# Gate projections of a hybrid layer computed in the state space stage and passed through DRAM

**Profiler page.** The page is one execution under the profiler, slowest core; times in us unless marked ns, Lnnn a source line. Parts: engine busy times, 40 slices in busy tenths (PEclk is TensorE's granted clock), DMA queues, the critical chain, the costliest instruction groups (busy, mean ns, idle before and its releaser), DMA issues.

```text
span 2461.6 us, 36621 instructions; the slowest of 8 cores (2447.9 to 2461.6 us)
## 1 busy us (share of the span) xinstructions
PE 1907.6 (77%) x11308; PEld 965.7 (39%) x11308; DVE 1333.2 (54%) x1549; ACT 1137.5 (46%) x1744; POOL 738.3 (30%) x811
## 2 busy tenths in 40 slices
PE   4588698798798567777778686877777658999996
PEld 1247356365365223333333333332333223444442
DVE  2232533524524457787878788787878640111126
ACT  4245635644544545555656556465556431111222
POOL 0030430430420305142332516160523323224424
PEclk9799999899899878788778788787788658999999
DMA  9220120210200331222313132222223047256316
GB/s 291 71 62 18 48 73 18 80 58 1 86 18 1 117 85 49 54 75 54 79 43 85 41 76 61 63 74 59 74 55 78 25 108 221 77 147 171 93 59 215
DMA packets 329586, 194.91 MB, mean 79 GB/s; under 512 B 142902, under 2 KB 316854, under 8 KB 329335
## 3 DMA queue, kind: packets, MB, share of 16 engines
q1 hardware_dynamic: 329400, 192.58, 27.9%
HBM read 165.53 MB, written 27.01 MB: 78 GB/s over the span
## 4 chain that ended last, share of the span: by engine, by line
PE 55%; DVE 13%; ACT 12%; issue 10%; DMA 4%; SPq 2%; POOL 2%; DVEq 1%; ACTq 1%; POOLq 0%
PE ps_all L1403 11%; PE ps_all L618 9%; PE ps_all L1764 8%; PE ps_all L1761 4%; PE ps_all L1454 4%; PE ps_all L1456 4%; PE ps_all L615 3%; DVE acc L1305 2%; DVE S L1318 2%; DVE S L1322 2%; PE ps_all L645 2%; ACT Dec L1217 2%; PE ps_all L195 1%; PE ps_all L1776 1%; PE ps_all L1415 1%
## 5 line engine op out<-in xcount | busy, mean ns | idle before, releaser
L1403 PE MATMUL ps_all<-hT,wbfS 128*128 128x512 bf16 (+1 forms) x1728 | 440.2, 406 | 18.6 <-ACT wbfS L1147 12.9
L1305 DVE SCALAR_TENSOR_TENSOR acc<-raw,vecs_s,acc 128x2308 f32<-128x2308 f32 (+1 forms) x128 | 349.8, 2733 | 5.1
L1544 POOL TENSOR_TENSOR tt<-tt,szT 128x512 f32<-128x512 f32 x64 | 128.2, 2024 | 623.0 <-DVE tt L1348 623.0
L1555 POOL TENSOR_TENSOR xw<-xs_tm,wall 128x256 bf16<-128x256 bf16 x272 | 254.5, 970 | 113.9 <-ACT xs_tm L1190 77.3
L1403 PEld LDWEIGHTS ps_all<-hT,wbfS 128*128 128x128 bf16 x1728 | 173.4, 106 | 229.6 <-issue 103.9
L618 PE MATMUL ps_all<-wbfR,hT 128*128 128x256 bf16 x2176 | 251.9, 277 | 8.6 <-DVE rt L563 8.6
L1764 PE MATMUL ps_all<-yb,wA 128*128 128x512 bf16 x1024 | 232.0, 380 | 0.0
L618 PEld LDWEIGHTS ps_all<-wbfR,hT 128*128 128x128 bf16 x2176 | 214.7, 99 | 42.3 <-issue 10.8
L1454 PE MATMUL ps_all<-negm_s,identb_s 128*128 128x512 bf16 x256 | 122.2, 477 | 121.5 <-ACT Dec L1217 71.6
L1217 ACT ACTIVATE Dec<-ps_all 128x1024 f32<-128x1024 f32 x128 | 130.9, 1023 | 172.9 <-PE ps_all L1456 144.6
L1331 DVE TENSOR_TENSOR Ms<-ps_all,Dec 128x1024 bf16<-128x1024 f32 x128 | 155.6, 1216 | 94.5 <-ACT Dec L1217 51.9
(11 more groups left out here) (173 smaller groups left out, 3102.8 us busy)
## 6 DMA issues: line engine op xcount, KB each, us to landing
Eb<-ec_scr SPq DMA_DIRECT2D x256, 128.0 KB, 6.4
wstR<-w_in SPq DMA_DIRECT2D x24, 1024.0 KB, 5.7
wstS<-w_in SPq DMA_DIRECT2D x48, 512.0 KB, 7.2
xt<-x SPq DMA_DIRECT2D x16, 512.0 KB, 13.9
wm<-w_mod SPq DMA_DIRECT2D x4, 2048.0 KB, 19.6
yrT_scr<-yT SPq DMA_DIRECT2D x32, 256.0 KB, 2.3
ysT_scr<-yo SPq DMA_DIRECT2D x64, 128.0 KB, 5.0
wstF<-w_ret_o SPq DMA_DIRECT2D x16, 512.0 KB, 4.4
```

What stands on the lines that cost most here:

```text
L1305: e.scalar_tensor_tensor(out=acc[:, lo:], in0=src, scalar=wk, in1=acc[:, lo:], op0=ALU.mult, op1=ALU.add).then_inc(s_tap, 1)
L1403: ins = e.matmul(bank(6 + (n - 1) % 2)[:, 0:cnt], lhsT=w[:, kc, :], rhs=hT[:, kc, t0:t0 + cnt], start=(kc == 0), stop=(kc == 7))
L1544: e.tensor_tensor(out=tt[k][:], in0=tt[k][:], in1=szT[:, k, b * 512:(b + 1) * 512], op=ALU.mult).then_inc(s_gz, 1)
L1555: ins = e.tensor_tensor(out=xw[:, n % 4, d, :].rearrange("p (h q) -> p h q", h=4), in0=xs_tm[g % 2][:, t, :].rearrange("p (h q) -> p h q", ...
```

**Starting point.**

| | before |
|---|---|
| time, median of 3 runs | 2470.58 us |
| profiled execution, its own time | 2463.54 us |
| its span on the slowest core (1) | 2461.6 us |
| PE / DVE / ACT / POOL busy | 77% / 54% / 46% / 30% |
| state space stage, about | 890 to 2010 us |
| output stage, about | 2020 to 2461 us |
| DMA over the span | 79 GB/s |

**Computes.**

```python
h_l = rmsnorm(x, p['norm_pre']) * (1.0 + scale_l) + shift_l            # (2048, 1024) per core
q_l, k_l, v_l, g_l, z_l, xbc_l, dt_l, gt_l = jnp.split(h_l @ p['w_in'], IN_OFFSETS, axis=-1)   # gt_l: (2048, 2048)
...
xbc = silu(dwconv_centred(xbc, ...))       # 5 taps; then split into xs, B, C for 8 groups
yl_f, _ = chunk_scan(...)                  # forward and backward scans over chunks
...
o_ret = (yr * silu(g_ret)) @ p['w_ret_o']
ys = (ys * silu(z)); ys = ys * rsqrt(mean(ys * ys over a group of 256) + EPS)
o_ssd = (ys * p['ssd_norm_w']) @ p['w_ssd_o']
g_r, g_s = jnp.split(gates, 2, axis=-1)
out_l = (sigmoid(g_r) * o_ret + sigmoid(g_s) * o_ssd) @ p['w_out']
x_new = x + gate_l * rmsnorm(out_l, p['norm_post'])
```

**Patch.** The 64 gate blocks (16 weight pieces x 4 token blocks) are computed in the state space stage: in each odd chunk of groups 0 to 6 (one or two weight pieces a group, 40 blocks in all), and 24 blocks over the 16 chunks of group 7. ScalarE copies each to a bf16 tile `gst`, a DMA stores it to `gT_scr`, and the output stage loads 512-column tiles of it into `gt` for the sigmoid; its product with 16 matmuls now turns over 4 banks. To fit, `wbf` has 4 tiles, `yo` shares the memory of `sq`, `CT` loses its context columns, and `onesb` is one column, broadcast.

```diff
-            wbf = [sb("wbfS%d" % i, [128, 8, 128], BF16, ph) for i in range(3)]
+            wbf = [sb("wbfS%d" % i, [128, 8, 128], BF16, ph) for i in range(4)]
+            gst = sb("gst", [128, 512], BF16, ph)
-            yo = [sb("yo%d" % k, [128, 512], BF16, ph) for k in range(2)]
+            yo = sq
+            GATES = [[0], [1, 2], [3], [4, 5], [6], [7, 8], [9], [10, 11, 12, 13, 14, 15]]
+            def slot_list(g, c):
+                if g == 7:
+                    return [(7, "g%d" % GATES[7][j // 4], j % 4) for j in range(24) if j * 16 // 24 == c]
+                x = [(g + 1, k, b) for k in (1, 2, 3) for b in range(len(tile_blocks(k)))][c:c + 1]
+                if c % 2 == 1 and c // 8 < len(GATES[g]):
+                    x.append((g, "g%d" % GATES[g][c // 8], c // 2 % 4))
+                return x
+            def seam_casts(g):
+                return [(g + 1, 1), (g, "g%d" % GATES[g][0])] if g < 7 else [(7, "g10"), (7, "g11")]
+            def slot_casts(g, c):
+                if g == 7:
+                    return {2: [(7, "g12")], 4: [(7, "g13")], 7: [(7, "g14")], 9: [(7, "g15")]}.get(c, [])
+                x = {3: [(g + 1, 2)], 7: [(g + 1, 3)], 10: [(g + 1, "z0")], 13: [(g + 1, "z1")]}.get(c, [])
+                return x + ([(g, "g%d" % GATES[g][1])] if c == 5 and len(GATES[g]) > 1 else [])
...
 sync_S
-                        wload((g + 1, 1))
+                    for u in seam_casts(g):
+                        wload(u)
...
+                        for x in slot_list(g, c):
+                            if x in N_GST:
+                                e.wait_ge(s_pev, N_PP[x])
+                                e.dma_start(out=gT_d[...], in_=gst[:]).then_inc(s_gsd, 16)
+                        for u in slot_casts(g, c + 1) if c < 15 else []:
+                            wload(u)
                         if c % 4 == 0 and c >= 8:
                             store(g, c // 4 - 2)
...
 scalar_S
+                def gate_evac(x):
+                    ...
+                    if m >= 2:
+                        e.wait_ge(s_gsd, 16 * (m - 1))
+                    e.wait_ge(s_pp, n)
+                    e.activation(out=gst[:], in_=bank(6 + (n - 1) % 2), func=AF.Copy).then_inc(s_pev, 1)
                 def square(g, b):
                     for k in range(2):
                         e.wait_ge(s_gz, 8 * g + 2 * b + k + 1)
+                        if 4 * g + b >= 1:
+                            e.wait_ge(s_yd[k], 16 * (4 * g + b))
...
-                        if g < 7 and s == 13:
-                            cast((g + 1, 1))
+                        if s in (13, 14):
+                            cast(seam_casts(g)[s - 13])
...
 sync_F
+                def gload(br, fo):
+                    for tb in range(4):
+                        m = 8 * br + fo
+                        if m >= 1:
+                            e.wait_ge(s_sg, 4 * (m - 1) + tb + 1)
+                        e.dma_start(out=gt[tb][:], in_=gT_d[m * 128:(m + 1) * 128, tb * 512:(tb + 1) * 512]).then_inc(s_gt[tb], 16)
...
 scalar_F
-                    e.activation(out=sg[n % 2][:], in_=bank(2 + n % 2), func=AF.Sigmoid).then_inc(s_sg, 1)
+                    e.activation(out=sg[n % 2][:], in_=gt[tb][:], func=AF.Sigmoid).then_inc(s_sg, 1)
...
 tensor_F
-                    if n >= 3:
-                        e.wait_ge(s_mm, n - 2)
-                    for kc in range(8):
-                        ins = e.matmul(bank(2 + n % 2), lhsT=wG[m % 3][:, kc, :], rhs=hT[:, kc, 256 + tb * 512:256 + (tb + 1) * 512], start=(kc == 0), stop=(kc == 7))
-                    ins.then_inc(s_pG, 1)
+                    if n >= 5:
+                        e.wait_ge(s_mm, n - 4)
                     for kc in range(16):
-                        ins = e.matmul(bank(n % 2), lhsT=wA[m % 3][:, kc, :], rhs=yb[tb][:, kc, :], start=(kc == 0), stop=(kc == 15))
+                        ins = e.matmul(bank(n % 4), lhsT=wA[m % 3][:, kc, :], rhs=yb[tb][:, kc, :], start=(kc == 0), stop=(kc == 15))
```

More of the change, by code:

```diff
@@ L48, in build_program @@
     segc_d = din("segc", [64, 2560], BF16)
-    onesb_d = din("onesbc", [128, 128], BF16)
+    onesb_d = din("onesbc", [128, 1], BF16)
     msk_d = din("mskc", [64, NTOK])
@@ L55, in build_program @@
     rr_d = nc.dram_tensor("rr_scr", [2, 3, 64, NLAT], BF16, kind="Internal").ap()
+    gT_d = nc.dram_tensor("gT_scr", [2048, NLAT], BF16, kind="Internal").ap()
     gt_d = nc.dram_tensor("gt_scr", [1, 1024], F32, kind="Internal").ap()
@@ L97, in build_program @@
             rdec = sb("rdec", [128, 8], F32, ph)
+            sc1 = sb("sc1", [128, 8, 2], F32, ph)
+            shf = sb("shf", [128, 8, 2], F32, ph)
             cct = sb("cct_s", [128, 8, 2], F32, ph)
@@ L937, in build_program @@
             gpsimd_D(nc.gpsimd)
+        s_gsd = sem("s_gsd")
         s_yd = [sem("sS_yd%d" % k) for k in range(2)]
@@ L948, in build_program @@
             BT = sb("BT", [128, 2308], BF16, ph)
-            CT = sb("CT", [128, 2308], BF16, ph)
+            CT = sb("CT", [128, NLAT], BF16, ph)
             xs_tm = [sb("xs_tm%d" % p, [128, 18, 256], BF16, ph) for p in range(2)]
@@ L961, in build_program @@
             negm = sb("negm_s", [128, 2, 128], BF16, ph)
-            onesb = sb("onesb", [128, 128], BF16, ph)
+            onesb = sb("onesb", [128, 1], BF16, ph)
             tt = [sb("tt%d" % k, [128, 512], F32, ph) for k in range(2)]
@@ L1009, in a_list @@
                 return [(g, "z", j) for j in range(8)] + ([(g + 1, 0, b) for b in range(5)] if g < 7 else [])
-            def l_list(g):
-                return [(g + 1, k, b) for k in (1, 2, 3) for b in range(len(tile_blocks(k)))] if g < 7 else []
+            GATES = [[0], [1, 2], [3], [4, 5], [6], [7, 8], [9], [10, 11, 12, 13, 14, 15]]
[6 more added lines that the diff above has]
+                return x
+            def l_list(g):
+                return [x for c in range(16) for x in slot_list(g, c)]
+            def seam_casts(g):
[5 more added lines that the diff above has]
+                return x + ([(g, "g%d" % GATES[g][1])] if c == 5 and len(GATES[g]) > 1 else [])
             PP = PRE + [x for g in range(8) for x in a_list(g) + l_list(g)]
             N_PP = order(PP)
-            UNITS = [(0, 0), (0, 1), (0, 2), (0, 3)]
+            UNITS = [(0, 0), (0, 1), (0, 2), (0, 3), (0, "z0"), (0, "z1")]
             for g in range(8):
-                UNITS += [(g, "z0"), (g, "z1")] + ([(g + 1, 0), (g + 1, 1), (g + 1, 2), (g + 1, 3)] if g < 7 else [])
+                UNITS += ([(g + 1, 0)] if g < 7 else []) + seam_casts(g) + [u for c in range(16) for u in slot_casts(g, c)]
             N_U = order(UNITS)
@@ L1038, in unit_of @@
                 return (g, "z%d" % (b // 4)) if k == "z" else (g, k)
+            N_GST = order(x for x in PP if str(x[1])[0] == "g")
             def unit_col(u):
                 g, k = u
+                if str(k)[0] == "g":
+                    return 12352 + int(k[1:]) * 128
                 if k in ("z0", "z1"):
@@ L1122, in sync_S @@
                             eload(g + 1, c - 13)
[L1123 to L1130, removed]
+                        for x in slot_list(g, c):
+                            if x in N_GST:
+                                n = N_GST[x]
+                                e.wait_ge(s_pev, N_PP[x])
+                                j = int(x[1][1:])
+                                e.dma_start(out=gT_d[j * 128:(j + 1) * 128, x[2] * 512:(x[2] + 1) * 512], in_=gst[:]).then_inc(s_gsd, 16)
+                        for u in slot_casts(g, c + 1) if c < 15 else []:
+                            wload(u)
                         if c % 4 == 0 and c >= 8:
@@ L1138, in sync_S @@
                     e.wait_ge(s_yd[k], 16 * 32)
+                e.wait_ge(s_gsd, 16 * 64)
                 end_phase(e, 4)
@@ L1144, in cast @@
                     e.wait_ge(s_wst, 16 * (n + 1))
-                    if n >= 3:
-                        e.wait_ge(s_pp, U_END[UNITS[n - 3]])
-                    e.activation(out=wbf[n % 3][:], in_=wst[:], func=AF.Copy).then_inc(s_cast, 1)
+                    if n >= 4:
+                        e.wait_ge(s_pp, U_END[UNITS[n - 4]])
+                    e.activation(out=wbf[n % 4][:], in_=wst[:], func=AF.Copy).then_inc(s_cast, 1)
                 def raw_evac(x):
@@ L1158, in raw_evac @@
                     e.activation(out=raw[k % 2][:, r0:r0 + w], in_=bank(6 + (n - 1) % 2)[:, 0:w], func=AF.Copy).then_inc(s_pev, 1)
+                def gate_evac(x):
+                    n = N_PP[x]
+                    m = N_GST[x]
+                    if m >= 2:
+                        e.wait_ge(s_gsd, 16 * (m - 1))
+                    e.wait_ge(s_pp, n)
+                    e.activation(out=gst[:], in_=bank(6 + (n - 1) % 2), func=AF.Copy).then_inc(s_pev, 1)
                 def z_evac(g, j):
@@ L1177, in conv_silu @@
                             e.wait_ge(s_scr, 4 * g)
```

(56 more changed lines are left out.)

4 lines of the change are left out of this document (removed).

**Estimate beforehand.** TensorE was taken to bound the output stage and group 7, neither TensorE nor VectorE to be saturated in the other chunk loops. 2470 - 95 + 35 + 25 + 25 + 30 = 2490 us, rounded to 2485; range 2415 to 2555.

**After the run.** Run time went up by 1.1%.

| | before | after |
|---|---|---|
| median of all runs | 2466.47 us | 2532.27 us |
| ratio after / before | | 1.0112, 95% interval 1.0079 to 1.0145 |
| profiled execution, span on its slowest core | 2461.6 us | 2491.7 us |

The two medians hold executions in which the cores of one die ran at a lower TensorE clock; the ratio leaves those out. The kernel became 1.1% slower, about 28 us.

What follows compares the result with a forecast made beforehand.

Steps and rivals of the forecast that it cites:

- 115 us lost in the state space stage: State space stage: +35 us groups 0 to 6 matmuls, +25 group 7, +25 first-decay waits, +30 chunk casts and squares.
- The output stage: Output stage, TensorE-bound: about 62 of 64 blocks each give back 1.72 us, 107 us, less 12: 95 us shorter.
- the change of branches: Output stage: yb loaded again under fewer covering matmuls, gate tiles queue behind it; 12 us taken off the gain.
- The matmuls in the chunk loops: State space stage: 40 blocks, 69 us, half hidden by slack, +35 us; group 7's 24 blocks, 41 us, partly hidden, +25.
- The rise of the clock in group 7: Group 7, TensorE-limited at clock 0.55: the clock rises and partly hides 41 us of added matmuls, leaving +25 us.
- The wait at the seam: Before a group's first decay, ScalarE waits for the gate weight's load and cast: 3 us, 8 times, +25 us.
- The shared buffer of squares and output, and the casts in the chunks: Chunks: casts wait for loads behind table loads, squares for the previous store; slack hides most, +30 us.

**Why the prediction was right, and which of its terms were not.**

The prediction was 2485 us, within 2% of before, and the kernel came out 1.1% slower, at 2491 to 2493 us. It set 95 us won in the output stage against 115 us lost in the state space stage; the traces of the slowest cores show 94.4 won and 130 lost.

**The main cause.** The gate blocks were moved from a stage in which TensorE was the limit, where they cost their full 1.72 us each, into a stage in which ScalarE and SyncE wait for each other in program order, and there they brought DMAs and waits that cost more than the matmuls. The state space stage grew by 130.1 us (1030.3 to 1160.4). With the gate stores issued by ScalarE instead of SyncE, four staging tiles for the last group and the normalised output in another buffer, 58 of these were gone and the kernel was at 0.9886 of the one before. With seven eighths of the gate matmuls left out on top of that another 37 went. In the means of the eight cores these are 53 and 41 of 119 us. Of the 36 that remained, 16 lie in the eight state parts, where the added wait for a weight piece stands, 15 in the last group's chunk loop, where TensorE was busy for 58.8 of 67.5 us at a granted clock of 0.50 of 2.4 GHz, and 5 in the rest; no run takes these apart further.

**The output stage: right.** A block of 24 matmuls every 5.17 us was to become one of 16 every 3.45 us for 62 blocks, less 12 us at the change of branches where the next 8.4 MB are awaited. The blocks came at 3.5 us; at the change of branches TensorE stood idle for 7.5 us and two blocks behind it took 5.30 us, 11 us together; the stage became 94.4 us shorter where 95 was forecast.

**The matmuls in the chunk loops: over, on a limit that other waits hid.** I counted +35 us for 40 blocks in groups 0 to 6 and +25 for 24 in group 7, 60 in all. With seven eighths of these matmuls left out and nothing else changed, the stage was only 16 us shorter and group 7's loop not at all (99.6 against 99.3 us), since the waits for DMAs grew in their place. Only with the waits out of the way were they worth 37 us. That is a net figure: leaving them out also lowered the clock of those that stayed, in group 7 from 0.93 to 0.50. With all matmuls in place and the waits gone, group 7's loop took 72.6 us, 20 more than before, with TensorE busy for 68.5 of them: there my +25 was near, and it was the single staging tile and the stores' waits that I had not costed. The rise of the clock in group 7 that I counted on came: the granted clock went from 0.55 to 0.84 of 2.4 GHz when the gate blocks filled the stretch.

**The wait at the seam: right in kind, half the size.** The gate's weight piece can be loaded only when the single staging tile is free, and ScalarE stands before the first decay of a group: I took 3 us, eight times, 25 us. (My own terms give 4: the cast before done at 1402.9, a load of 7.2 and a cast of 1 us, so 1411.1 against 1407.1.) The wait is 3.7 us in group 3, but part of it lies over a wait that was there before: the eight state parts grew by 13 us together, and with no gate weights loaded those of the first seven groups were back at their length (209.6 against 209.8 us).

**The shared buffer of squares and output, and the casts in the chunks: right that they wait, wrong that each costs.** I took +30 us for both. The squares do wait 27 us for stores; but with three of four output blocks in a buffer of their own the stage was as long as with the shared one (1161.1 us; 5 us shorter in the mean of the eight cores), and the casts' waits for their loads rose, from 63 to 84 us in that mean. That the two are links of one loop through SyncE's program fits this, and is not shown by itself.

**What the sum lacked.** First, SyncE: its program waits for each gate copy of ScalarE before it goes on to the loads of decays and weights and the stores of the outputs, and it stood 178 us there from 1000 to 2000 us. ScalarE waits for just those loads and stores. With the gate stores issued by ScalarE, groups 0 to 6 were 32 us shorter (1029.8 to 997.5; 24 us in the mean of the eight cores). The Trainium skill, DMA: Bandwidth & Descriptors, "Anatomy of one DMA — SWDGE (gpsimd) path", says that DMA engines don't wait on semaphores and that the wait stands on the issuing sequencer; the trace agrees, for DMAs that SyncE issues, with 35 waits of SyncE's queue for that copy. The Trainium skill says on the same page, "Issuing engines are not separate DMA queues", that a second issuing engine saves only the time to initiate. Here the second issuer took out of SyncE's program the 23 us that 40 issues had taken there and the 178 us of waits as well, and no run tells which of the two the 32 us came from. Second, the one tile `gst`: in group 7's loop 15 of 20 copies waited for the store before them, 42.2 us of its 99.3. Four tiles took 18 us off. I had costed group 7 by TensorE's busy share alone, and so had +25 us where +46 came.

The last two would have been found by asking, for each new instruction in an in-order program, what it waits for and what stands behind it. That the sum was near is in part luck. The matmuls were over by some 23 us (60 against 37) and the seam by 12 (25 against 13), and the other waits, for which I had 30, make up what is left of the 130 us, about 80 (an estimate, since the parts overlap).

**What to carry to other kernels.**

Work moved into another engine's idle time is paid at what the destination's waits cost, not at its own duration: write down for each moved piece its staging tile, its store and its load, and follow in which in-order program each of these waits. A store that waits for a late engine does not belong in the program that issues everybody's loads; issue it from the engine that made the data, and give it two or more tiles, since its landing is then part of the loop. When one wait is taken away and the next one grows by as much, look for the queue that both share. And when matmuls are left out to see what they cost, read the granted clock beside the time: those that stay may run slower for it.

**What the runs showed of the hardware.**

The landing time of a 128 KB store from SBUF went from 3.2 to 6.1 us (median) when ScalarE issued it beside SyncE's loads instead of SyncE in turn with them; on the eight cores it was 2.7 to 3.6 and 4.4 to 6.1 us. Why was not separated.

TensorE's granted clock went with how full its work was. Group 7's chunk loop, with gaps of 0.3 us before many groups of small matmuls, ran at a mean of 0.55 of 2.4 GHz, and at 0.84 once gate blocks of 8 full matmuls stood among the small ones. With the waits for stores out of the way as well it ran at 0.93. With one matmul in each gate block it ran at 0.52, and without the waits at 0.50.

Two blocks of the output stage behind waits of 2.7 and 2.2 us took 5.30 us at a granted clock of 0.68; the block before them, behind a wait of 0.9 us, took 3.6 us at 1.00.
